# Value products with the V blocks stationary in column tiles, and probabilities divided before they are turned

## The chip, the cores and the metric

The kernel runs on the eight cores of one Trainium2 chip. Each core has TensorE (matmul), VectorE, ScalarE, GpSimd and the queue engine SyncE, and 16 DMA engines. Each core computes one prompt stream of 4096 positions and two of the sixteen sample streams. The metric is the device time, in microseconds, of the slowest core.

## The reference, cut to what matters

One layer: half a SwiGLU, a mixer (windowed attention beside a gMLP), and half a SwiGLU again, with RMS norms around each. The attention part, for 64-query blocks that see their own chunk of 64 keys and two before:

```
s = q k^T / 8 + bias                      (16 query heads, 2 key-value heads, head size 64)
p = softmax([s, sink])[..., :-1]          (the sink adds exp(sink) to the denominator only)
o = p v
merged = sigmoid(ga) * (o @ w_branch_attn) + sigmoid(gb) * (gm @ w_branch_gmlp)
```

## The kernel before, in words

The prompt is cut into 8 tiles of 512 positions. Four stages of the first FFN come first (two tiles at a time), then 8 mixer stages, one for each tile, each followed by an FFN stage whose gate and up products have already been computed inside the mixer. The last mixer also carries the sample rows.

Inside a mixer, `middle_steps` writes out by hand the order in which every engine goes through its steps. It is a loop over h = 0..7. Iteration h begins with the scores of the groups 2h and 2h+1 (`S`; a group is 4 heads of one block of 128 queries against 256 keys). From h = 2 on it has the value products of the pair h-2 (`V`) next. Seven fills follow (eight for h = 0, fourteen for h = 7): large products of 8 matmuls with 512 columns, which belong to other parts of the layer: Q and A and B (ScalarE evicts these), then `FG` and `FU`, the gate and up products of the next FFN (ScalarE takes a tanh of each `FG`, L1366, then VectorE multiplies at L1844; `FU` is evicted by VectorE alone, L1853). These fills keep TensorE at work while the softmax of a pair goes through the other engines. All fills and the gating products `D` rotate over three PSUM banks: a step can start when the step three places before it in the rotation has been evicted (`rot_wait`).

The softmax of a group g: VectorE adds bias to the scores (L1714) and takes the row minimum (`N`, L1723); for blocks u = 0 and 1, that is in iterations of even h, a VectorE instruction on 4 elements (L1708) first writes the sink column. GpSimd adds the sink to the minimum (L1971), ScalarE takes four exponentials (`E`, L1266, with the row sums) and, for a pair, the exponential of the sink (L1274). The unnormalised probabilities stand in `Pb`, two buffers. SyncE's queue then turns each group by a DMA transpose (`P`, L2361, `hbuf<-area`, as `PT` lies in hbuf). `V` (L879) multiplies with the turned probabilities stationary, 128x128, and 64 columns of V moving: 8 matmuls for a group, 16 for a pair, with queries on the rows of the result. For the pair, GpSimd adds row sums and sink term (L1979), VectorE takes the reciprocal (L1730) and multiplies the products by it into `obuf` (`O`, L1736). A second DMA transpose for each group (`T`, L2370, `area<-obuf`) turns `obuf` into `AT`, the moving operand of the branch product after the loop (L1083).

GpSimd also multiplies the gating products (`D`, L1960), merges the two branches after the loop (L1993), and, in the first and third mixer, issues DMAs at its `V` steps that convert weights. SyncE's one queue holds, besides the transposes, the loads of the weight ring (six slots; a piece of a ring is used by two fills), the loads and stores of x, and the transposes of the next stages. Each of its entries can wait on a semaphore and holds back what stands behind it.

## Time and profile before

| | us |
|---|---|
| median of 3 runs (2954.66 to 3387.06) | 3259.47 |
| the profiled execution | 2960.43 |
| its span on core 6, the slowest | 2958.6 |
| TensorE busy, of that span | 2892.1 (98%) |
| VectorE busy | 1367.7 (46%) |
| ScalarE busy | 975.5 (33%) |
| GpSimd busy | 290.3 (10%) |

The profile is of one execution. The engines' busy times add up to more than the span, since they work side by side; what counts is which of them ends last in each stretch. The eight cores took 2942.6 to 2958.6 us in it. The other two of the three runs are longer by 300 and 427 us, while the third, 2954.66 us, agrees with the profiled one to 0.2%.

### The profile page before, as it was taken

The page shows a single profiled execution, that of the slowest core. Times are in us where ns is not written, and L with a number is a line of the kernel's source. Part 1 is how long each engine was busy: PE and PEld are TensorE (multiplying, and loading weights), DVE is VectorE, ACT ScalarE, POOL GpSimd, SP SyncE. Part 2 cuts the span into 40 slices and gives each one's busy share as a digit, 9 for nine tenths or more (in the row PEclk, how much of TensorE's full clock was granted, in tenths as well). Part 3 has the DMA queues.
Part 4 walks back from the last instruction along what each step waited for, and adds up shares of the span by engine and source line. Part 5 has one row for each costly group of instructions (what it writes and reads, how often), then busy time and mean ns, then how long its engine had stood idle before and what let it go on. Part 6 is the DMA issues. An engine that isn't in the chain of part 4 may idle for free.

```text
span 2958.6 us, 48648 instructions; the slowest of 8 cores (2942.6 to 2958.6 us)
## 1 busy us (share of the span) xinstructions
PE 2892.1 (98%) x16060; PEld 1354.3 (46%) x16060; DVE 1367.7 (46%) x2453; ACT 975.5 (33%) x2527; POOL 290.3 (10%) x407
## 2 busy tenths in 40 slices
PE   6999999998999999999999999999999999999998
PEld 3444444444444444444444444444444444444454
DVE  3223232221344654654664564565475465546532
ACT  3202211121225425514523632541551452353221
POOL 1110120110001011010110101101101011010100
PEclk9999999999999999999999999999999999999999
DMA  9997999999888999999788788778887988858663
GB/s 195 218 181 188 230 154 210 190 198 186 258 238 217 233 243 253 231 224 289 179 215 262 208 187 250 242 190 234 260 185 221 282 180 220 244 152 190 205 212 109
DMA packets 515028, 633.30 MB, mean 214 GB/s; under 512 B 305296, under 2 KB 390912, under 8 KB 514656
## 3 DMA queue, kind: packets, MB, share of 16 engines
q1 hardware_dynamic: 413264, 578.01, 73.0%
q0 software_dynamic: 101520, 52.17, 15.9%
q8 instruction: 136, 2.23, 0.3%
q14 instruction: 108, 0.88, 0.1%
HBM read 548.23 MB, written 104.78 MB: 221 GB/s over the span
## 4 chain that ended last, share of the span: by engine, by line
PE 90%; DMA 5%; SPq 2%; ACT 1%; issue 1%; DVE 0%; DVEq 0%; ACTq 0%; POOLq 0%
PE ps L658 55%; PE ps L763 18%; PE ps L1125 4%; PE ps L1083 4%; PE ps L964 4%; DMA ring<-wsc 2%; SPq L2084 1%; PE ps L879 1%; DMA ring<-f1u 1%; PE ps L857 1%; PE ps L707 1%; ACT area L1266 1%; DMA hbuf<-area 1%; DMA x<-xp 1%; DMA hT<-post 1%
## 5 line engine op out<-in xcount | busy, mean ns | idle before, releaser
L658 PE MATMUL ps<-hT,ring 128*128 128x512 bf16 x7264 | 1616.4, 379 | 15.7 <-DMA ring<-wsc 13.7
L658 PEld LDWEIGHTS ps<-hT,ring 128*128 128x128 bf16 x7264 | 695.3, 98 | 828.2 <-issue 24.2
L763 PE MATMUL ps<-ring,area 128*128 128x512 bf16 x2768 | 603.6, 380 | 4.6 <-DVE post L1518 2.6
L763 PEld LDWEIGHTS ps<-ring,area 128*128 128x128 bf16 x2768 | 269.8, 98 | 332.7 <-issue 11.9
L1199 ACT ACTIVATE junk<-ps 128x512 bf16<-128x512 f32 (+1 forms) x198 | 116.3, 594 | 809.7 <-PE ps L763 439.7
L1610 DVE TENSOR_TENSOR area<-ps,sgt 128x512 bf16<-128x512 f32 x220 | 125.3, 589 | 416.6 <-PE ps L658 369.8
L1266 ACT ACTIVATE area<-sgt,nm 128x256 bf16<-128x256 f32 (+1 forms) x512 | 251.0, 494 | 82.0 <-DVE nm L1723 80.6
L1213 ACT ACTIVATE sgt<-ps 128x512 f32<-128x512 f32 x220 | 108.1, 515 | 442.9 <-PE ps L658 419.8
L1518 DVE TENSOR_TENSOR post<-ps,gpoF 128x512 f32<-128x512 f32 x96 | 63.0, 687 | 324.3 <-ACT junk L1199 285.4
L1844 DVE SCALAR_TENSOR_TENSOR post<-post,ps 128x512 f32<-128x512 f32 x176 | 120.0, 685 | 195.4 <-ACT post L1366 195.4
L658 PE MATMUL ps<-area,ring 128*128 128x512 bf16 x864 | 197.9, 382 | 0.0
L1366 ACT ACTIVATE post<-ps 128x512 f32<-128x512 f32 x176 | 103.3, 591 | 249.9 <-PE ps L658 249.9
L1714 DVE TENSOR_TENSOR sgt<-ps,x 128x1024 f32<-128x1024 f32 (+1 forms) x128 | 150.6, 1201 | 72.5 <-PE ps L857 72.5
L1723 DVE TENSOR_REDUCE nm<-sgt 128x4 f32<-128x1028 f32 (+1 forms) x128 | 151.4, 1198 | 0.0
L1853 DVE SCALAR_TENSOR_TENSOR area<-post,ps 128x512 bf16<-128x512 f32 x176 | 117.7, 683 | 34.1 <-PE ps L658 32.7
L658 PEld LDWEIGHTS ps<-area,ring 128*128 128x128 bf16 x864 | 84.1, 98 | 101.4 <-issue 3.8
L1577 DVE SCALAR_TENSOR_TENSOR x<-post,rpost,x 128x1024 f32<-128x1024 f32 x76 | 93.5, 1280 | 77.9 <-DMA x<-x2d 65.3
L1178 ACT ACTIVATE junk<-x 128x1024 bf16<-128x1024 f32 x96 | 101.0, 1053 | 86.4 <-DVE x L1577 47.1
L1971 POOL TENSOR_TENSOR dsk<-nm,sink 128x8 f32<-128x8 f32 x64 | 12.7, 199 | 1123.2 <-DVE nm L1723 1123.2
L1125 PE MATMUL ps<-ring,area 128*128 128x512 bf16 x512 | 112.3, 379 | 0.0
L964 PE MATMUL ps<-ring,hT 128*128 128x512 bf16 x512 | 112.3, 379 | 0.0
L1083 PE MATMUL ps<-area,ring 128*128 128x512 bf16 x512 | 112.3, 379 | 0.0
(202 smaller groups left out, 1898.3 us busy)
## 6 DMA issues: line engine op xcount, KB each, us to landing
ring<-wsc SPq DMA_DIRECT2D x660, 512.0 KB, 4.9
x<-x1d SPq DMA_DIRECT2D x16, 2048.0 KB, 10.4
x<-xp SPq DMA_DIRECT2D x13, 2048.0 KB, 17.9
wsc<-ring SPq DMA_DIRECT2D x33, 512.0 KB, 10.4
x2d<-x SPq DMA_DIRECT2D x32, 512.0 KB, 5.3
yp<-x SPq DMA_DIRECT2D x32, 512.0 KB, 4.6
x1d<-x SPq DMA_DIRECT2D x28, 512.0 KB, 12.0
x<-x2d SPq DMA_DIRECT2D x7, 2048.0 KB, 14.6
```

Of the source, the lines that this page charges most:

```text
L658: ins = e.matmul(out=out, lhsT=ring[:, slot, kc * 256 + lc * 128:kc * 256 + (lc + 1) * 128], rhs=rhs_of(kc), start=(kc == 0), stop=(kc == 7))
L763: ins = e.matmul(out=down_bank(k, i, half, tt), lhsT=act[:, fc, tt * 128:tt * 128 + 128], rhs=ring[:, sd, at + n * 512:at + (n + 1) * 512] ...
L964: ins = e.matmul(out=out, lhsT=hT[:, kc, tt * 128:(tt + 1) * 128], rhs=ring[:, slot, kcl * 512:(kcl + 1) * 512], start=(kc == 0), stop=(kc ...
L1083: ins = e.matmul(out=bank(k, 1, c % 4), lhsT=ring[:, slot, kc * 256 + (c % 2) * 128:kc * 256 + (c % 2 + 1) * 128], rhs=AT[:, kc, :], start ...
L1125: ins = e.matmul(out=down_bank(k, i, half, tt), lhsT=mTsp[:, kc * 64:kc * 64 + 128] if i else mT[:, kc, tt * 128:tt * 128 + 128], rhs=ring ...
L1199: e.activation(out=out[:P, 0:n], in_=down_bank(k, i, half, tt)[:P, 0:n], func=AF.Square, accum_out=pss[:P, half, c:c + 1]).then_inc(S["sqo ...
L1266: ins = e.activation(out=Pb[:, g % 2, h4 * 256 + lo:(h4 + 1) * 256], in_=negS[:, g % 2, h4, lo:256], func=AF.Exp, scale=-1.0, bias=nm[:, u ...
L1610: e.tensor_tensor(out=out, in0=up_at, in1=sg, op=ALU.mult).then_inc(S["act"], up("act", k, i, fc))
L1714: e.tensor_tensor(out=negS[:, g % 2, :, lo:256].rearrange("p (c h) x -> p c h x", c=2), in0=pair.rearrange("p (h c x) -> p c h x", c=2, h= ...
L1723: e.tensor_reduce(out=nm[:, u, 4 * p:4 * p + 4], in_=negS[:, g % 2, :, lo:257], axis=mybir.AxisListType.X, op=ALU.min).then_inc(S["ttr"], ...
L1844: e.scalar_tensor_tensor(out=t2b[:, i % 4, :], in0=t2b[:, i % 4, :], scalar=1.0, in1=rot_bank(k, (kind, i)), op0=ALU.add, op1=ALU.mult).th ...
L1853: e.scalar_tensor_tensor(out=actx[:, i, :], in0=t2b[:, i % 4, :], scalar=0.5, in1=rot_bank(k, (kind, i)), op0=ALU.mult, op1=ALU.mult).then ...
```

## The change

V's blocks become the stationary operand: for a group, two blocks of keys and two key-value heads, each with 128x64 weights, in two column tiles of the array (rows 0 to 63 and 64 to 127 of the result), and 256 columns of turned probabilities moving (2 heads x 128 queries). That is 4 matmuls for a group. The result has features on its rows and queries on its columns, so VectorE copies it straight into `AT`; `obuf`, its DMA transposes and their semaphores are gone.

The division can't be made on that result, where queries lie along the columns. GpSimd makes it on the probabilities before they are turned: a new step `R`, after fill i = 4 of each iteration (i = 5 for h = 0 and 1), in which GpSimd adds the row sums, VectorE takes the reciprocal, and GpSimd multiplies the two groups of the pair, 128x1024 bf16 each, in place. The transposes wait for that product (`psc`), not for the exponentials, and stand later in the order: that of group 2h after fill 6 (before, after fill 3), that of group 2h+1 after fill 0 of the next iteration (before, after fill 6). A third buffer `Pb2` joins `Pb`; the exponentials of a group wait for the transpose of the group three before it (before, two before). The gating steps `D` move: from after fills 4 to 7 of h = 0 and 3 to 6 of h = 1, to after fills 1, 2, 3, 4 and 0, 2, 3, 5.

```diff
+GATING = [(0, 1), (0, 2), (0, 3), (0, 4), (1, 0), (1, 2), (1, 3), (1, 5)]
 def middle_steps(st):
...
-            out += {1: [("N", 2 * h + 1), ("E", 2 * h)], 3: [("E", 2 * h + 1), ("P", 2 * h)],
-                    6: [("P", 2 * h + 1)]}.get(i, [])
+            out += {1: [("N", 2 * h + 1), ("E", 2 * h)], 3: [("E", 2 * h + 1)],
+                    6: [("P", 2 * h)]}.get(i, [])
+            if (h, i) in GATING:
+                out.append(("D", GATING.index((h, i))))
+            if i == (4 if h > 1 else 5):
+                out.append(("R", h))
+            if h and i == 0:
+                out.append(("P", 2 * h - 1))
+            if h == 7 and i == 7:
+                out.append(("P", 15))
...
 # TensorE, values(k, m)
-                    for h4 in range(4):
-                        at = (g % 2) * 256 + h4 * 64
-                        for blk in range(first, 2):
-                            ins = e.matmul(out=bank(k, 0, 0)[:, at:at + 64], lhsT=PT[:, g % 4, 2 * h4 + blk, :],
-                                           rhs=Vaug[:, u + blk, h4 % 2, :], start=(blk == first), stop=(blk == 1))
+                    at = (g % 2) * 256
+                    turned = PT[:, g % 4, :, :].rearrange("p (c h b) q -> p h b c q", c=2, h=2)
+                    for blk in range(first, 2):
+                        for h in range(2):
+                            ins = e.matmul(out=bank(k, 0, 0)[64 * h:64 * h + 64, at:at + 256], lhsT=Vaug[:, u + blk, h, :],
+                                           rhs=turned[:, h, blk, :, :], start=(blk == first), stop=(blk == 1))
...
 # ScalarE, exponentials(k, g)
-                if g >= 2:
-                    w.wait_ge("tp%d" % ((g - 2) % 4), k, g - 2)
+                if g >= 3:
+                    w.wait_ge("tp%d" % ((g - 3) % 4), k, g - 3)
...
 # VectorE
+            def reciprocals(k, m):
+                w.wait_ge("dsum", k, m)
+                if m:
+                    w.wait_ge("psc", k, 2 * m - 1)
+                e.reciprocal(out=rden[:, :, :], in_=dsum[:, :, :]).then_inc(S["den"], up("den", k, m))
             def values(k, m):
-                e.tensor_tensor(out=obuf[:, m % 2, :, :].rearrange("p g (h d) -> p (g h) d", h=4),
...
+                e.tensor_copy(out=AT[:, 2 * p:2 * p + 2, u * 128:(u + 2) * 128].rearrange("p c (g q) -> p c g q", g=2),
+                              in_=bank(k, 0, 0).rearrange("p (g c q) -> p c g q", g=2, c=2)).then_inc(S["obuf"], up("obuf", k, m))
...
 # GpSimd, at its step R (before: dsum alone, at V)
+                        w.wait_ge("den", k, i)
+                        for g in (2 * i, 2 * i + 1):
+                            lo = key_lo(st, group_of(g)[1])
+                            P4 = Pb_of(g).rearrange("p (h x) -> p h x", h=4)[:, :, lo:256]
+                            e.tensor_tensor(out=P4, in0=P4, in1=rden[:, g % 2, :].unsqueeze(2).to_broadcast([128, 4, 256 - lo]),
+                                            op=ALU.mult).then_inc(S["psc"], up("psc", k, g))
...
 # SyncE
-                w.wait_ge("expo", k, g)
+                w.wait_ge("psc", k, g)
...
-            def o_transposes(k, m):
...
```

## Rows read from the trace of the kernel before

**Rows 1.** The page's first part: busy time and share of the span, engine by engine.
```profile
PE 2892.1 (98%) x16060; PEld 1354.3 (46%) x16060; DVE 1367.7 (46%) x2453; ACT 975.5 (33%) x2527; POOL 290.3 (10%) x407
```
**Rows 2.** The waits of PE: us in total, times, longest us.
```profile
PE ps L658 <- DMA ring<-wsc: 13.7, 5, 8.2
PE ps L879 <- DMA hbuf<-area: 4.8, 1, 4.8
PE ps L887 <- ACT area L1349: 3.7, 6, 0.7
```
**Rows 3.** The timeline of PE, fourth mixer, start of h = 5: start, duration, instruction.
```profile
1704.40 0.64 PE L879 MATMUL ps<-Vaug,hbuf 128*128 128x64 bf16 x16
1704.88 12.25 PE L658 MATMUL ps<-hT,ring 128*128 128x512 bf16 x56
```
**Rows 4.** The timeline of PE, around two batches in column tiles (L806), sample rows.
```profile
829.24 0.81 PE L763 MATMUL ps<-ring,area 128*128 128x512 bf16 x3
829.98 1.06 PE L806 MATMUL ps<-ring,area 128*64 128x256 bf16 x16
830.98 1.90 PE L763 MATMUL ps<-ring,area 128*128 128x512 bf16 x8
...
2936.09 1.94 PE L806 MATMUL ps<-ring,area 128*64 128x256 bf16 x32
2937.96 2.33 PE L791 MATMUL ps<-ring,area 128*128 128x512 bf16 x10
```
**Rows 5.** Groups by line of GpSimd: busy us, mean ns of one, idle before.
```profile
L1993 POOL TENSOR_TENSOR area<-sgt,post 128x512 bf16<-128x512 f32 x64 | 78.9, 1266 | 174.1 <-DVE sgt L1880 173.7 <-DVE x L1804 0.5
L1960 POOL TENSOR_TENSOR area<-post,area 128x512 bf16<-128x512 f32 x64 | 73.9, 1155 | 116.8 <-DVE post L1777 116.8
...
L2009 POOL TENSOR_TENSOR gpre<-gpre,area 64x1024 f32<-64x1024 f32 x1 | 2.3, 2348 | 0.0
```
**Rows 6.** The timelines of DVE and of POOL, first mixer, start of h = 2.
```profile
937.55 0.75 DVE L1777 SCALAR_TENSOR_TENSOR post<-ps,lnc,tab 128x512 f32<-128x512 f32 x1 [1.20 <-PE ps L887]
938.89 0.73 DVE L1708 SCALAR_TENSOR_TENSOR sgt<-nsink 128x4 f32<-128x4 f32 x1
...
938.45 1.15 POOL L1960 TENSOR_TENSOR area<-post,area 128x512 bf16<-128x512 f32 x1 [0.80 <-DVE post L1777]
```
**Rows 7.** Timelines of ACT, PE and DVE, fourth mixer, end of h = 3, h = 4.
```profile
1688.10 0.20 ACT L1274 ACTIVATE esx<-dsk 128x8 f32<-128x8 f32 x1
...
1691.68 6.64 PE L658 MATMUL ps<-hT,ring 128*128 128x512 bf16 x30
...
1692.18 0.16 DVE L1708 SCALAR_TENSOR_TENSOR sgt<-nsink 128x4 f32<-128x4 f32 x1
...
1695.72 0.68 DVE L1844 SCALAR_TENSOR_TENSOR post<-post,ps 128x512 f32<-128x512 f32 x1
```
**Rows 8.** Timelines of DVE and PE, fourth mixer, end of h = 5, h = 6.
```profile
1715.93 1.29 DVE L1844 SCALAR_TENSOR_TENSOR post<-post,ps 128x512 f32<-128x512 f32 x2 [2.53 <-ACT post L1366]
1717.91 0.16 DVE L1708 SCALAR_TENSOR_TENSOR sgt<-nsink 128x4 f32<-128x4 f32 x1
...
1719.12 0.16 DVE L1708 SCALAR_TENSOR_TENSOR sgt<-nsink 128x4 f32<-128x4 f32 x1
...
1721.45 0.68 DVE L1853 SCALAR_TENSOR_TENSOR area<-post,ps 128x512 bf16<-128x512 f32 x1
...
1718.08 8.15 PE L658 MATMUL ps<-hT,ring 128*128 128x512 bf16 x37
```
**Rows 9.** DMA issues: transposes, times, median us from issue to landing.
```profile
hbuf<-area SPq DMA_TRANSPOSE x128, 4.9
area<-obuf SPq DMA_TRANSPOSE x128, 3.8
```
**Rows 10.** The chain that ended last, third mixer, before its last value products.
```profile
1257.97 16.55 DMA hbuf<-area
```
**Rows 11.** The timeline of ACT, fourth mixer, h = 6: the first exponential of group 13.
```profile
1724.79 0.50 ACT L1266 ACTIVATE area<-sgt,nm 128x256 bf16<-128x256 f32 x1
```

More of the change, by code:

```diff
@@ L29 @@
         "kv kcopy vcopy kvst u ugelu gvp gv gelu bn lnx vnr vn q qcopy "
-        "score tta ttr dsk dsks expo esx pv den dsum obuf ga tga gb tgb gat gadd gm carry "
+        "psc score tta ttr dsk dsks expo esx pv den dsum obuf ga tga gb tgb gat gadd gm carry "
         "bg ba t1 t2 mg mgs lp ld setup "
@@ L210, in middle_steps @@
             out.append(fill.pop(0))
-            out += {1: [("N", 2 * h + 1), ("E", 2 * h)], 3: [("E", 2 * h + 1), ("P", 2 * h)],
-                    6: [("P", 2 * h + 1)]}.get(i, [])
+            out += {1: [("N", 2 * h + 1), ("E", 2 * h)], 3: [("E", 2 * h + 1)],
[8 more added lines that the diff above has]
+                out.append(("P", 15))
             if h >= 2 and i == 2:
                 out.append(("O", h - 2))
-            if h >= 2 and i == 4:
-                out.append(("T", h - 2))
-            if h == 0 and i >= 4:
-                out.append(("D", i - 4))
-            if h == 1 and 3 <= i < 7:
-                out.append(("D", i + 1))
             if h == 7:
-                out += {6: [("V", 6)], 7: [("O", 6)], 9: [("T", 6)], 13: [("V", 7), ("O", 7)]}.get(i, [])
+                out += {6: [("V", 6)], 7: [("O", 6)], 13: [("V", 7), ("O", 7)]}.get(i, [])
     assert not fill
-    out += [("G", 0), ("G", 1), ("T", 7)] + [("G", c) for c in range(2, 8)]
+    out += [("G", c) for c in range(8)]
     if not st.rider:
@@ L338, in build_program @@
         junk = sb("junk", [128, 2, 512], BF16)
-        obuf = sb("obuf", [128, 2, 2, 256], BF16)
+        Pb2 = sb("Pb2", [128, 1024], BF16)
         xsb = sb("xsb", [64, D], F32)
@@ L1087, in branch @@
                         ins.then_inc(S["ba"], up("ba", k, 0, c))
-                for g in range(8, 12):
-                    w.wait_ge("to%d" % (g % 4), k, g)
+                w.wait_ge("obuf", k, 5)
                 for c in range(4):
                     branch(c, 0, 6)
-                for g in range(12, 16):
-                    w.wait_ge("to%d" % (g % 4), k, g)
+                w.wait_ge("obuf", k, 7)
                 for c in range(8):
@@ L1724, in minima @@
                                 op=ALU.min).then_inc(S["ttr"], up("ttr", k, g))
+            def reciprocals(k, m):
[3 more added lines that the diff above has]
+                e.reciprocal(out=rden[:, :, :], in_=dsum[:, :, :]).then_inc(S["den"], up("den", k, m))
             def values(k, m):
                 p, u = group_of(2 * m)
-                w.wait_ge("dsum", k, m)
-                e.reciprocal(out=rden[:, :, :], in_=dsum[:, :, :]).then_inc(S["den"], up("den", k, m))
                 w.wait_ge("pv", k, 2 * m + 1)
-                w.wait_ge("den", k, m)
-                if m >= 2:
-                    w.wait_ge("to%d" % ((2 * m) % 4), k, 2 * m - 4)
-                    w.wait_ge("to%d" % ((2 * m + 1) % 4), k, 2 * m - 3)
-                e.tensor_tensor(out=obuf[:, m % 2, :, :].rearrange("p g (h d) -> p (g h) d", h=4),
-                                in0=bank(k, 0, 0).rearrange("p (h d) -> p h d", h=8),
-                                in1=rden[:, :, :].rearrange("p g h -> p (g h)").unsqueeze(2).to_broadcast([128, 8, 64]),
-                                op=ALU.mult).then_inc(S["obuf"], up("obuf", k, m))
+                if m == 0:
+                    w.wait_ge("gat", k, 0, 7)
+                e.tensor_copy(out=AT[:, 2 * p:2 * p + 2, u * 128:(u + 2) * 128].rearrange("p c (g q) -> p c g q", g=2),
+                              in_=bank(k, 0, 0).rearrange("p (g c q) -> p c g q", g=2, c=2)).then_inc(S["obuf"], up("obuf", k, m))
             def rider_scores(k, s):
@@ L1863, in mixer @@
                         w.wait_ge("bg", k, 0, i)
+                        w.wait_ge("obuf", k, 7)
                         e.scalar_tensor_tensor(out=t2b[:, i, :], in0=tgb[:, i, :], scalar=1.0, in1=rot_bank(k, ("G", i)),
@@ L2360, in p_transpose @@
                     w.wait_ge(hT_sem(k + 1, 0), k + 1, 0)
-                e.dma_start_transpose(out=PT[:, g % 4, :, :], in_=Pb[:, g % 2, 0:1024]).then_inc(S[name], up(name, k, g, by=16))
-            def o_transposes(k, m):
-                w.wait_ge("obuf", k, m)
-                if m == 0:
-                    w.wait_ge("gat", k, 0, 7)
-                for g in (2 * m, 2 * m + 1):
-                    p, u = group_of(g)
-                    name = "to%d" % (g % 4)
-                    e.dma_start_transpose(out=AT[:, 2 * p:2 * p + 2, u * 128:(u + 1) * 128], in_=obuf[:, m % 2, g % 2, :]).then_inc(
-                        S[name], up(name, k, g, by=16))
+                e.dma_start_transpose(out=PT[:, g % 4, :, :], in_=Pb_of(g)).then_inc(S[name], up(name, k, g, by=16))
             for tt in range(4):
```

16 lines of the change are left out of this document (10 added, 6 removed).

## The prediction

> **What bounds the kernel now.** The first part of the page [rows 1] says TensorE: 2892.1 of 2958.6 us, no other engine over half. The list of PE's waits [rows 2] says how tight that is: in all eight mixers together it waits 4.8 us for a turned group and 3.7 us for evictions around the gating steps. So nothing outside TensorE can give back more than these few microseconds and part of the 13.7 us for weights, whereas every instruction that makes TensorE longer, and every eviction that comes too late for the three-bank rotation, is added to the time. The timeline of one iteration [rows 3] shows the rest: 16 value matmuls, then 56 of the fills without a gap. I therefore ask two things: what a pair's value products cost TensorE in either form, and what the new GpSimd work delays.
>
> **TensorE.** The old form takes 1704.88 - 1704.40 = 0.48 us for a pair [rows 3]: 16 starts 0.03 apart. The new form has 8 matmuls of 256 columns in two column tiles. The kernel already has such matmuls, L806 [rows 4]: 16 of them take 1.00 us up to the next full-array matmul, 32 take 1.87 us. So 16 more cost 0.87, 0.109 for each two, which run side by side, and 0.13 goes for changing the tiling. Eight cost 4 x 0.109 + 0.13 = 0.57 us: 0.09 more than now, 64 pairs, 5.5 us. The V steps of pairs 6 and 7 stand between full-array fills, where today nothing changes; there the way in costs too. L763's third start is 829.24 + 2 x 0.216 = 829.67, and L806 follows 0.31 later in place of 0.216: 0.09 x 16 = 1.5 us. Together **+7 us** (bounds +3, if the drains hide in those that the scores already cause, and +29, see the third rival).
>
> **GpSimd and the small VectorE instruction.** New are 128 multiplies of 128x1024 in place. The nearest rows [rows 5]: 2.35 us for 1024 elements of a row in place (f32, 64 partitions); 1.16 and 1.27 us for 512, doubled 2.3 and 2.5. I take 2.35, between 2.1 and 2.6; bf16 on both sides and the broadcast reciprocal are in no row. 300 us more on an engine busy for 290 is no bound by itself, as a pair has 4.7 in its 13.2 us. But GpSimd gets in VectorE's way at one place. In [rows 6] the 4-element L1708 takes 0.73 us in place of 0.16 [rows 7]: it starts at 938.89 and ends at 939.62, when the L1960 that GpSimd began at 938.45 is over (939.60). L1708 reads two operands from SBUF; the L1714 behind it, one from PSUM, is not lengthened. The Trainium skill, SBUF — State Buffer, section Who interferes with whom, says the same of the port: a VectorE instruction with two SBUF inputs and a GpSimd instruction that reads SBUF exclude each other for the whole instruction, whichever came first; by it the multiplies hold L1708 as below, and without it this term would be nought and the sum 2970.
>
> Today GpSimd is idle when most L1708 come. After the change the two multiplies fall on them, in each iteration of even h (odd ones have no L1708). Worked out in the fourth mixer, with 0.15 us from engine to engine (L1777 ends at 938.30, L1960 begins at 938.45 [rows 6]) and 0.2 for a small instruction [rows 7]:
> - h = 4 [rows 7]: the sink exponential ends at 1688.30; sum, reciprocal and three hops, 0.85, lead to 1689.15. The multiplies run to 1691.5 and 1693.85. L1708, due at 1692.18, ends at 1693.85 in place of 1692.34: 1.5 late, and so is all behind it in VectorE's order, among it the L1844 that frees the first fill's bank: 1696.40 becomes 1697.9, for TensorE 1698.05. The fourth fill wants that bank at 1691.68 + 3 x 1.73 = 1696.86. **TensorE stands 1.2 us.**
> - h = 6 [rows 8]: here the reciprocal stands behind an L1844 that waits for ScalarE, until 1716.6, so the multiplies run from 1716.95 to 1719.3 and 1721.65. The first L1708 (due 1717.91) is held to 1719.3, the second, 1.2 later, to 1721.65: 2.4 late in place of 1719.28. The L1853 that frees the first bank ends at 1724.5, not 1722.13; wanted at 1718.08 + 5.18 = 1723.26. **1.4 us.**
> - h = 2: its R comes behind a gating multiply, and the first fills are evicted by ScalarE, which has more room: I take 0, at most 1.
>
> That is 2.6 us for each mixer, **+21 us** for eight; from 0 (if L1708 slips in ahead each time, or the slack is larger elsewhere) to +45 (if it loses against both multiplies each time).
>
> **The chain to the value products.** A pair's two multiplies end 2.2 us (h = 3) or 3.6 us (h = 5) after the first fill of the next iteration has begun, at 1691.68 and 1718.08 [rows 7, 8]. A transpose lands 4.9 us after its issue [rows 9], so group 11 is there at some 1726.6 to 1728; an iteration takes 1718.08 - 1704.88 = 13.2 us, so its V comes at 1704.40 + 2 x 13.2 = 1730.8 [rows 3]. Group 10 lands at 1719.3 + 4.9 = 1724.2, just ahead of the exponentials of group 13, which must wait for it and start at 1724.79 today [rows 11], later afterwards. Both are hidden by 3 and 0.6 us or more, in quiet mixers. In the third mixer the last transpose took 16.55 us [rows 10] and made the 4.8 us of PE's wait; it is now queued one fill, 1.73 us, later. There and in the first mixer, where weights are still being converted, I add **+3 us** (from -5, if the load falls with the removed transposes, to +10).
>
> **SyncE, and what costs nothing.** 128 issues of `obuf` transposes, landing in 3.8 us [rows 9], leave SyncE's queue and the DMA engines; no wait of PE named them, so nothing is gained but a little room. What stays is held longer: SyncE stands at P(2h) until the multiply ends, some 2 us, and at P(2h+1) as long again, with ring loads behind it. A ring piece serves two fills, 3.46 us, and five more are loaded: 17 us of cover against the delay plus a landing. If it were gone, each load would cost these 2 us. VectorE's copy into `AT` has as many elements as the multiply it replaces; the reciprocal only moves; the branch product's wait for a DMA becomes one for that copy, with eight fills of cover either way. The gating steps come earlier, where they find ScalarE at the exponentials of group 0 rather than of 1; their waits are 3.7 us in all [rows 2] and I leave them so, from -4 to +8.
>
> **The sum.** 2960.4 + 7 + 21 + 3 = 2991, say **2990 us**. It stands against the profiled execution, 2960.43 us, which is 9% under the median of the three runs shown (3259.47): two of those were 300 and more above it, and I forecast for executions like the profiled one. About 2% (59 us) is what a measurement of this kernel can tell from no change.
>
> **The rivals.**
> *Hidden, 2960 to 2970 (chance 0.22).* The multiplies miss L1708 or the delay is absorbed, and only TensorE's 7 us are left. For it: the slack before the fourth fill is 1696.86 - 1696.40 = 0.46 in h = 4 but 1.1 in h = 6, and a reciprocal some 0.5 us later or earlier changes who meets whom. Against it: both multiplies together are 4.7 us wide, and two L1708 1.2 us apart must pass.
> *Slower by over 2%, 3020 to 3100 (0.13).* The GpSimd multiply is much longer than 2.35. Its place is the same: each microsecond more of it ends the second multiply 2 us later, so both stalls grow by 2, and h = 2 joins. 59 us less 10 is 6.1 for each mixer in place of 2.6, so it decides from 3.2 us on; at 4.2 the stalls are some 11 for a mixer, 3060, and E and V begin to wait for their transposes as well. Against it are all three rows of GpSimd; for it, that no row has bf16 on both inputs' side with a broadcast.
> *Column tiles one after the other, about 3015 (0.04).* Eight matmuls at 0.109 are 0.87 us and not 0.44: +28. Against it: L806's pairs. The Trainium skill, TensorEngine Tiling (Array Packing), Restrictions, says that column tiling switches the fast weight load off; if eight loads in line set the pace it would come out like this. L806 has as many loads as matmuls and keeps its 0.109 for two [rows 4].
> *Not slower, 2935 to 2955 (0.05).* The DMA load was what held TensorE for 13.7 + 4.8 us [rows 2], and fewer transposes free it. Against it: only 4.8 of that is a turned group's, once.
> The forecast, 2970 to 3015, has 0.56.
>
> **The range.** From 2955, which holds the hidden case and a part of the last, to 3035, which holds the forecast's upper bounds and the beginning of the slow case. Over 2% slower is above 3020: 0.13 and the forecast's tail, 0.15. Over 2% faster is below 2901: 0.02 at most, as TensorE's own work alone is 2892.
>
> **What would show it.** L879's group: about half as many matmuls, 0.57 us from its first start to the next fill. GpSimd's multiply near 2.35 us, two in a row, beginning 1 us after L1274. L1708's longest at 1 to 2.3 us in even h and unchanged in h = 0; then a wait of PE's L658 for VectorE's L1844 or L1853 at the fourth fill of h = 4 and h = 6, 1.2 and 1.4 us. If PE shows no such wait the second term was wrong; if it waits for `hbuf<-area`, the chain was; if the multiply takes over 3.2, the first slow rival holds.

## The result, and the profile after

Median of five runs 2977.49 us (2976.78 to 2980.08), against 2948.36 to 2954.66 for the kernel before, run beside it: **1.0092, 95% interval 1.0079 to 1.0106, some 27 us slower**. The profiled execution took 2976.78 us, 16 more than the profiled one of before.

In some executions, of either kernel, the cores of one die or of both show a lower granted clock and take longer; the comparisons here leave these out, the two long ones behind the 3259.47 us given ahead of the prediction among them, and where the only profile is of such an execution, the cores of the other die are read.

One name is wrong ahead of the result. The prediction calls the stage of [rows 10], 1110 to 1359 us on core 6, the "third mixer", and the introduction says that weights are converted in the "first and third mixer". It is the **second** mixer; the code counts the FFN stages between them. "Fourth mixer" for [rows 3, 7, 8, 11] is right.

The first part of the page of after (busy us, share of the span, instructions) and, from its third part, the queue that carries transposes and loads:

```profile
PE 2908.0 (98%) x15556; PEld 1344.5 (45%) x15556; DVE 1389.0 (47%) x2453; ACT 978.0 (33%) x2527; POOL 526.4 (18%) x536
...
q1 hardware_dynamic: 376400, 569.61, 68.2%
```

Against [rows 1] TensorE has 504 instructions fewer and is busy 16 us longer; GpSimd works 236 us more. The DMA engines carry 478,159 packets in place of 515,028. The waits of PE, slowest core (us in total, times, longest us):

```profile
PE ps L888 <- DMA hbuf<-area: 14.4, 2, 8.3
...
PE ps L896 <- ACT area L1339: 4.7, 6, 0.8
PE ps L666 <- DMA ring<-wsc: 3.9, 1, 3.9
...
PE ps L666 <- DVE post L1854: 1.3, 2, 1.0
```

Lines have moved: L888 is the old L879, L666 the old L658, L896 the old L887, L1854 the old L1844, and the sink column L1708 is L1715. Beside [rows 2], the wait for turned groups rose from 4.8 to 14.4 us, and the wait for L1854, which the second term of the prediction lives on, is 1.3 us in all, 1.0 of it behind the start of the last mixer.

The wait for weights, 13.7 us in [rows 2] and 3.9 here, can't be compared so, as most of it lies ahead of the first mixer, where the change does nothing. The kernel before, core 6, from 0 to 869 us and then from 867 us to the end:

```profile
PE ps L658 <- DMA ring<-wsc: 11.4, 3, 8.2
```

```profile
PE ps L658 <- DMA ring<-wsc: 2.4, 2, 1.5
```

The 3.9 us after lie wholly ahead of the first mixer.

The same by stage, as a mean over the eight cores, worked out from the first start of the key-value product L940 (before: L931) of each mixer in the trace:

| us | before | after | difference |
|---|---|---|---|
| start of the first mixer | 867.5 | 857.3 | -10.2 |
| first mixer | 240.1 | 247.0 | +6.9 |
| second mixer | 241.9 | 249.5 | +7.6 |
| mixers three to six together | 958.2 | 964.4 | +6.2 |
| seventh | 240.6 | 242.4 | +1.8 |
| eighth, with the rest | 401.9 | 404.6 | +2.7 |

The six rows add up to +15.0; the mean of the eight spans differs by 15.1. Nothing of the change lies ahead of the first mixer, and before with one edit (e4 below) starts it at 859.0: the profiled execution of before had started late, 5.8 of the 10.2 us by longer waits of TensorE for its ring of weights (14.0 against 8.2 us there, as a mean over the cores). Without that row the change costs **25.2 us**, which is what the runs say. It is in two parts: 14.5 us in the two mixers in which weights are converted, and a small even loss everywhere else, some 1.6 us for a mixer and 2.7 in the last stage.

**The even part.** PE's timeline, fourth mixer, at h = 5 and 6:

```profile
1711.41 0.63 PE L888 MATMUL ps<-hbuf,Vaug 128*64 128x256 bf16 x8
1711.97 12.26 PE L666 MATMUL ps<-hT,ring 128*128 128x512 bf16 x56
1724.16 0.61 PE L865 MATMUL ps<-kbd,area 64*128 64x256 bf16 x8
1724.70 0.63 PE L888 MATMUL ps<-hbuf,Vaug 128*64 128x256 bf16 x8
```

A pair takes 1711.97 - 1711.41 = 0.56 us up to the next fill, not 0.48 [rows 3], and the iteration of h = 5 13.29, not 13.20; those of h = 4 and h = 6 take 13.47 and 13.57. Then the lock, here the timelines of POOL and DVE in h = 4:

```profile
1695.18 0.20 POOL L1991 TENSOR_TENSOR dsum<-den,esx 128x8 f32<-128x8 f32 x1 [3.46 <-ACT esx L1281]
1695.90 3.74 POOL L1997 TENSOR_TENSOR area<-area,rden 128x1024 bf16<-128x1024 bf16 x2 [0.52 <-DVE rden L1738]
...
1698.32 0.69 DVE L1854 SCALAR_TENSOR_TENSOR post<-post,ps 128x512 f32<-128x512 f32 x1 [1.72 <-ACT post L1373]
1698.93 0.74 DVE L1715 SCALAR_TENSOR_TENSOR sgt<-nsink 128x4 f32<-128x4 f32 x1
1699.58 1.21 DVE L1721 TENSOR_TENSOR sgt<-ps,x 128x1024 f32<-128x1024 f32 x1
```

L1715 is held until the second multiply ends (1699.64), 0.74 us in place of 0.16 [rows 7]. In mixers two to seven four of the eight are held: one in h = 2 (0.91 us), one in h = 4 (0.74) and two in h = 6 (0.88 and 0.80). The longest of the run, in the last mixer, takes 1.77. By groups (busy us, mean ns of one | idle before):

```profile
L1997 POOL TENSOR_TENSOR area<-area,rden 128x1024 bf16<-128x1024 bf16 (+1 forms) x88 | 163.0, 1863 | 33.3 <-DVE rden L1738 33.3
...
L1715 DVE SCALAR_TENSOR_TENSOR sgt<-nsink 128x4 f32<-128x4 f32 x64 | 33.1, 516 | 0.0
```

A multiply is 1.87 us (3.74 for two), not 2.35. So the second one ends 1 us earlier than I had it, and in these mixers L1715 is held for 0.6 to 0.75 us more than its 0.16 and makes what is behind it late by about that much, not by 1.5 or 2.4.

**The two mixers with conversions.** The timelines of POOL and of SyncE's queue and the last step of the chain, second mixer, at the end of the loop:

```profile
1258.03 1.89 POOL L1997 TENSOR_TENSOR area<-area,rden 128x1024 bf16<-128x1024 bf16 x1
1259.87 2.88 POOL L1947 DMA_DIRECT2D wsc<-f2d  x4
...
1260.64 2.51 SPq L2378 DMA_TRANSPOSE hbuf<-area  x1
...
1260.64 18.33 DMA hbuf<-area
```

And the timeline of POOL in the kernel before, at the same place:

```profile
1253.03 0.71 POOL L1936 DMA_DIRECT2D wsc<-f2d  x1 [0.32 <-issue]
...
1261.58 2.16 POOL L1936 DMA_DIRECT2D wsc<-f2d  x3 [0.31 <-issue]
```

In the new order GpSimd has nothing to wait for at its `V` steps, as the row sums have moved to `R`. So the four conversions of V6, V7 and the end of the loop leave together, right behind the last multiply and so together with `P15`, the transpose of group 15 (in the first mixer it is two). Before, they left in two parts, one 5 us ahead of `P15` and three from 3.6 us behind it on [rows 10]. On the eight cores `P15` takes 11.2 to 16.1 us in the first mixer and 12.7 to 18.3 in the second, from issue to landing; before, 6.7 to 8.2 and 6.0 to 8.4, with one exception, the 16.55 us of [rows 10] on core 6. There the conversions left at about the same distances from `P15` as on the other cores, so that one late landing is not explained by them, and its cause stays open.

### The profile page after: what moved, and what is told of

Its sections match the earlier page's. It is cut to its first block, busy times and chain, and to the rows that moved or that the text cites. A ratio compares the mean times of both kernels' runs of the same rounds, so it can differ in the third digit from the quotient of the medians.

```text
span 2975.3 us, 47419 instructions; the slowest of 8 cores (2954.7 to 2975.3 us)
## 1 busy us (share of the span) xinstructions
PE 2908.0 (98%) x15556; PEld 1344.5 (45%) x15556; DVE 1389.0 (47%) x2453; ACT 978.0 (33%) x2527; POOL 526.4 (18%) x536
## 2 busy tenths in 40 slices
DMA packets 478159, 624.82 MB, mean 210 GB/s; under 512 B 268432, under 2 KB 354048, under 8 KB 477792
## 3 DMA queue, kind: packets, MB, share of 16 engines
q1 hardware_dynamic: 376400, 569.61, 68.2%
## 4 chain that ended last, share of the span: by engine, by line
PE 93%; DMA 4%; ACT 1%; issue 1%; DVE 1%; SPq 0%; DVEq 0%; POOL 0%; ACTq 0%; POOLq 0%
PE ps L666 58%; PE ps L771 19%; PE ps L1132 4%; PE ps L1092 4%; PE ps L973 4%; DMA ring<-wsc 1%; PE ps L888 1%; DMA hbuf<-area 1%; PE ps L865 1%; PE ps L715 1%; DMA ring<-f1g 1%; PE ps L940 0%; DMA x<-xp 0%; PE ps L896 0%; ACT area L1273 0%
## 5 line engine op out<-in xcount | busy, mean ns | idle before, releaser
L666 PE MATMUL ps<-hT,ring 128*128 128x512 bf16 x7264 | 1621.9, 379 | 9.5 <-DMA ring<-wsc 3.9
L666 PEld LDWEIGHTS ps<-hT,ring 128*128 128x128 bf16 x7264 | 692.9, 98 | 832.5 <-issue 35.1
L771 PE MATMUL ps<-ring,area 128*128 128x512 bf16 x2768 | 603.0, 379 | 2.2 <-DVE area L1499 1.1
L771 PEld LDWEIGHTS ps<-ring,area 128*128 128x128 bf16 x2768 | 269.0, 98 | 330.5 <-issue 10.0
L666 PE MATMUL ps<-area,ring 128*128 128x512 bf16 x864 | 200.5, 386 | 0.0
L1854 DVE SCALAR_TENSOR_TENSOR post<-post,ps 128x512 f32<-128x512 f32 x176 | 120.2, 683 | 159.7 <-ACT post L1373 159.7
L1273 ACT ACTIVATE area<-sgt,nm 128x256 bf16<-128x256 f32 (+1 forms) x352 | 172.5, 493 | 38.2 <-DVE nm L1730 37.4
L1997 POOL TENSOR_TENSOR area<-area,rden 128x1024 bf16<-128x1024 bf16 (+1 forms) x88 | 163.0, 1863 | 33.3 <-DVE rden L1738 33.3
L1983 POOL TENSOR_TENSOR dsk<-nm,sink 128x8 f32<-128x8 f32 x64 | 12.7, 198 | 805.6 <-DVE nm L1730 805.6
L666 PEld LDWEIGHTS ps<-area,ring 128*128 128x128 bf16 x864 | 84.7, 99 | 105.2 <-issue 9.0
## 6 DMA issues: line engine op xcount, KB each, us to landing
x1d<-x SPq DMA_DIRECT2D x28, 512.0 KB, 11.4
x<-x2d SPq DMA_DIRECT2D x7, 2048.0 KB, 12.7
```

What stands on the lines that cost most here:

```text
L666: ins = e.matmul(out=out, lhsT=ring[:, slot, kc * 256 + lc * 128:kc * 256 + (lc + 1) * 128], rhs=rhs_of(kc), start=(kc == 0), stop=(kc == 7))
L771: ins = e.matmul(out=down_bank(k, i, half, tt), lhsT=act[:, fc, tt * 128:tt * 128 + 128], rhs=ring[:, sd, at + n * 512:at + (n + 1) * 512] ...
L1273: ins = e.activation(out=Pb_of(g)[:, h4 * 256 + lo:(h4 + 1) * 256], in_=negS[:, g % 2, h4, lo:256], func=AF.Exp, scale=-1.0, bias=nm[:, u, ...
L1854: e.scalar_tensor_tensor(out=t2b[:, i % 4, :], in0=t2b[:, i % 4, :], scalar=1.0, in1=rot_bank(k, (kind, i)), op0=ALU.add, op1=ALU.mult).th ...
L1997: e.tensor_tensor(out=P4, in0=P4, in1=rden[:, g % 2, :].unsqueeze(2).to_broadcast([128, 4, 256 - lo]), op=ALU.mult).then_inc(S["psc"], up( ...
```

## The experiments

**e1: the sink columns written early**, all of them ahead of a pair of multiplies.

```diff
-                if u < 2:
+                if g < 2:
                     (sink column, L1715)
...
+                if g % 4 == 3 and g < 15:      # behind the row minimum of group g
+                    for b in range(2):
+                        (both sink columns of the next two groups)
```

> The changed kernel with one thing moved: for groups after the first four, VectorE writes the sink columns right after the row minimum of the last group of the four heads before, where GpSimd does not multiply, and no longer at the start of the even iterations. Theory of the prediction, port: in the changed kernel these 4-element instructions take 0.74 to 0.91 us in place of 0.16 because a GpSimd multiply is running, and that is what makes iterations h = 4 and h = 6 0.18 and 0.28 us longer than the others (13.47 and 13.57 against 13.29 us). Then they are 0.16 again, all iterations 13.29, a quiet mixer stage 240.6 us in place of 241.1, and the time 2974 in place of 2977.5. Rival, the two iterations are longer for another reason (the reciprocal that VectorE waits for): the instructions get short but the iterations stay at 13.47 and 13.57, and the time at 2977.5.

1.0089 [1.006, 1.0118], 2977.66 us: the total did not fall to the 2974 of the theory, and alone it can't show 5 us, as the first two mixers and the start scatter by more. The stages show it. The quiet mixers went from 241.1 to 240.6 and 240.7, the seventh from 242.4 to 241.7, the last stage from 404.6 to 402.7. The groups of DVE:

```profile
L1735 DVE SCALAR_TENSOR_TENSOR sgt<-nsink 128x4 f32<-128x4 f32 x48 | 6.2, 172 | 2.6
L1715 DVE SCALAR_TENSOR_TENSOR sgt<-nsink 128x4 f32<-128x4 f32 x16 | 2.5, 156 | 0.0
```

33.1 us in these instructions have become 8.7, and all iterations of a quiet mixer take the same 13.29 us again. The stages from the third mixer on gain 4.4 us: 1.8 in four, 0.7 and 1.9 in the last two. In the first two mixers a gain can't be seen under their spread of 242.8 to 253.9; at 0.5 for each, as in the quiet ones, it is an estimate of some **5 us in all, not 21**.

**e2: the division left out**; the transposes wait for the exponentials, and the probabilities stay undivided.

```diff
-                        for g in (2 * i, 2 * i + 1): (GpSimd's two multiplies)
...
-                w.wait_ge("psc", k, g)
+                w.wait_ge("expo", k, g)
```

> The changed kernel without GpSimd's 128 multiplies (the division is left out); the turned groups wait for the exponentials, at the new places in SyncE's order. Theory, late multiply: in the first two mixers the turned probabilities come late for the value products (14.4 us of waiting on the slowest core; these stages take 243 to 252 us in place of 240 to 243) because the transpose is issued only when the multiply has ended. Then the waits go, the first two mixers take 241 us each, the quiet ones 240.5, and the time is 2957 to 2960. Rival, place and traffic: the transposes are late by their new place in the queue and by the DMAs that convert weights in just these two mixers, and the multiply has no part in it. Then the first two mixers stay at 245 to 250 us and only some 4 us go with the sink columns: 2973.

1.0092 [1.0063, 1.0121]: **no gain from dropping 236 us of GpSimd work.** The quiet mixers are at 240.6 to 240.8, about as in e1, and the first two still 245.7 to 252.8 on cores 4 to 7. The timelines of POOL and of SyncE's queue and the chain, core 4, second mixer:

```profile
1251.92 2.90 POOL L1945 DMA_DIRECT2D wsc<-f2d  x4 [0.93 <-DVE rden L1736]
...
1255.97 4.04 SPq L2371 DMA_TRANSPOSE hbuf<-area  x1
...
1255.97 17.29 DMA hbuf<-area
```

The loss isn't that the multiplies end late. It stays as long as the four conversions leave with the last transposes.

**e3: all 17 conversions of the loop behind the first mixer's merge**, issued at once.

> The changed kernel with the 17 DMAs that GpSimd issues at its V steps of the first two mixers, to convert weights, all moved behind the merge of the first mixer. Theory, traffic: transposes land late where these DMAs share the DMA engines with them. Then the first two mixers' loops run like the others, no wait for a turned group is left, and the two stages sum up to some 482 us in place of 498: 2961, plus whatever the moved DMAs cost the weight loads behind the first mixer (0 to 5 us). Rival, late multiply alone: traffic or not, the transpose is issued too late, and the waits of 5 to 14 us stay: 2975 to 2980.

1.0305 [1.0249, 1.0361], 3045.53 us. The first mixer takes 241.0 us on seven cores and 241.7 on one: with no conversions in its loop its loss is gone. The second takes 305 to 331. The waits of PE, core 0:

```profile
PE ps L666 <- DMA ring<-wsc: 49.8, 9, 13.2
...
PE ps L973 <- DMA ring<-wsc: 8.4, 3, 5.3
```

The weights come too late there: in the second mixer TensorE waits 50 to 53 us for them on every core. In the same mixer its granted clock fell, from 1.00 in the one before to 0.84 on the mean on core 0 and 0.91 on core 4, and back to 0.99 and 1.00 in the next; cores 0 to 3 took 328 to 331 us and cores 4 to 7 305 to 311. The busy times of the engines by stretch, core 0, second mixer (behind those of PE, PEld, DVE, ACT and POOL stands the granted clock):

```profile
1100.00:1428.00 328.00, 275.11 (x1218) 119.27 (x1242) 136.47 (x237) 96.71 (x255) 58.36 (x58) 0.84 0.85 192
```

Without conversions beside it `P15` lands in 4.1 to 5.7 us. That the traffic is the cause in the first mixer is borne out; that it can be moved for 0 to 5 us was wrong by over 70, as the second mixer alone is 77 us over a quiet one.

**e4: the column tiles alone**, in the kernel before. The multiply into `obuf` and its DMA transposes stay as they were, so what reaches the branch product has rows and columns exchanged.

> The kernel before with the value products alone in the new form: V stationary in two column tiles, 4 matmuls for a group; all the rest, the multiply into obuf and the second transposes too, is as before, so the attention's output is not the reference's. Theory, TensorE: a pair costs 0.57 us in place of 0.48, and 0.09 more where it stands between full-array fills, so each quiet mixer takes 0.9 us more (240.4 in place of 239.5) and the time is 7 us over the kernel before, 2961. Rival, hidden: the drains cost nothing beyond those of the scores: 2956 or less, quiet mixers at 239.8. Rival, tiles in line: 2982.

1.0017 [0.9992, 1.0043], an interval that leaves out the tiles in line (2982) but holds both the theory and the hidden rival, so the mixers decide. Quiet mixers 240.4 us on most cores, +0.9 to 239.5, as expected and not 239.8; the first two 240.5 to 245.0. **TensorE's term stands: 0.9 us for a mixer, 7 in all.**

**e5: the conversions of V6, V7 and the end wait for group 15 to have landed**, in the changed kernel.

```diff
-                        if k == FIRST_M + 2 or k == FIRST_M and i:
+                        if i < 6 and (k == FIRST_M + 2 or k == FIRST_M and i):
                             convert_some(1)
-                if k == FIRST_M + 2:
-                    convert_some(2)
+                if k in (FIRST_M, FIRST_M + 2):
+                    w.wait_ge("tp3", k, 15)
+                    convert_some(4 if k > FIRST_M else 2)
```

> The changed kernel; of the weight-converting DMAs only those after the last V steps are touched: the two (first mixer) and four (second) that GpSimd issues in a burst right behind its last multiply now wait until the mixer's last turned group (group 15) has landed. Theory, burst: in the changed kernel GpSimd waits for nothing at its V steps any more, so these DMAs leave together at the moment at which the last group's transpose is issued, and it lands 16 to 18 us later; TensorE then stands 5 to 8 us before the last value products of each of the two mixers. Then that wait is gone, the first two mixer stages fall from 243-251 and 245-252 us to some 241 to 244 each, and the time from 2977.5 to 2965. Rival, load in general: the ring loads and the earlier conversions are enough to make a transpose late that is issued only 10 us before its use: the stages keep 3 us or more over the quiet 241.1, and the time stays over 2970.

1.0066 [1.0052, 1.008], 2967.96 us, between the 2965 of the theory and the 2970 of the rival: 7 to 8 us of the 27 are back. On cores 0 to 3 `P15` lands in 4.2 to 5.8 us in both mixers, from the same place in the order as in the changed kernel. The first mixer takes 241.0 to 243.9, the second 241.1 to 249.6, on two of the four cores over the 244 of the theory. What is left there has another name. The timeline of POOL and the waits of PE, core 1:

```profile
1252.68 1.89 POOL L1997 TENSOR_TENSOR area<-area,rden 128x1024 bf16<-128x1024 bf16 x1
1261.25 2.89 POOL L1947 DMA_DIRECT2D wsc<-f2d  x4 [6.67 <-DMA hbuf<-area]
...
PE ps L666 <- DMA ring<-wsc: 5.1, 3, 2.4
PE ps L771 <- DMA ring<-wsc: 4.7, 1, 4.7
```

Now it is ring loads that come late: in the second mixer core 1 waits 5.7 us for them (the 4.7 of L771 and 1.0 of the 5.1; the rest of the 5.1 lies ahead of the first mixer), where the changed kernel waits 0 to 0.3.

**e6: e1 and e5 together.**

> The two edits together: the sink columns written early and the last conversions waiting for the last turned group. If both causes are what they seem, they add up: quiet mixers 240.65 us, the first two at 241 to 243, the time 2961 to 2962, some 7 us over the kernel before, which is TensorE's tiling term alone. Rival, something else is left: 2968 or more.

1.0048 [1.0029, 1.0067], 2962.52 us. Mixers three to six 962.6 us together; means of the first two 242.5 and 243.4. In the stages the gains of e1 and e5 add up: the quiet mixers are those of e1, the first two near those of e5 (241.9 and 245.3 on its cores 0 to 3).

**e7: e5's edit in the kernel before.**

> The kernel before with the same edit to the conversions: those of the last V steps of the first two mixers wait for the turned group 15. Theory, burst: the kernel before has the same trouble in a small way, its second mixer takes 239.5 to 248.8 us over the cores; then it is 239.5 to 240.5 on every core and the time of the slowest core falls by 2 to 4 us, to 2950. Rival: the spread comes from elsewhere, and nothing moves by more than 1 us.

1.0026 [0.9994, 1.0058]: no gain. The second mixer takes 240.0 to 249.4 us. The waits of PE, core 1:

```profile
PE ps L658 <- DMA ring<-wsc: 6.2, 4, 2.4
...
PE ps L763 <- DMA ring<-wsc: 2.7, 1, 2.7
```

4.5 of the 6.2 us lie ahead of the first mixer, 4.5 us of both lines together in the second. `P15` lands in 4.2 to 5.2 us on all cores, and yet the theory's 239.5 to 240.5 did not come: TensorE waits 2.4 us for weights in the second mixer, as a mean over the cores, and had waited 0.9.

**e8: a group's multiply in four instructions of 128x256.**

> The changed kernel with each GpSimd multiply of 128x1024 cut into four of 128x256, one for each head. Theory, held for the whole instruction: VectorE's 4-element instruction waits for the end of the GpSimd instruction that runs, so it takes at most 0.16 + 0.5 in place of 0.74 to 0.91 us, and the iterations h = 4 and h = 6 lose most of their 0.18 and 0.28 us: quiet mixers 240.7 to 240.9 in place of 241.1, unless the four instructions are so much longer together (4 x 0.6 = 2.4 against 1.87) that it is given back. Rival, GpSimd's traffic slows it whatever the instruction: it stays at 0.7 to 0.9 us.

Groups of POOL and of DVE, different shapes apart, and the timeline of DVE in h = 4 of the fourth mixer, core 0:

```profile
L1998 POOL TENSOR_TENSOR area<-area,rden 128x256 bf16<-128x256 bf16 x340 | 196.6, 612 | 32.9 <-DVE rden L1738 32.9
...
L1715 DVE SCALAR_TENSOR_TENSOR sgt<-nsink 128x4 f32<-128x4 f32 x64 | 13.6, 213 | 0.0
...
1700.08 0.46 DVE L1715 SCALAR_TENSOR_TENSOR sgt<-nsink 128x4 f32<-128x4 f32 x1
```

GpSimd needs 4 x 0.61 = 2.4 us for a group in place of 1.87, and yet L1715 is held less, 213 ns on the mean and not 516, and the quiet mixers of cores 0 to 3 are 240.6 and 240.7 (one 241.0), as in e1. The L1715 shown ends at 1700.54, 0.02 us behind the multiply that ran (1699.91 to 1700.52), while the next one runs from 1700.48. VectorE is let in at the end of the instruction that is running: how long one instruction is decides, not how long GpSimd works. This, with e1, is also what the Trainium skill, SBUF — State Buffer, section Who interferes with whom, says of the shared port, an exclusive lock between VectorE's second input and GpSimd; the runs agree, 0.16 us against 0.74 to 0.91.

**e9: e1, and each of the conversions of the V steps waits for the value products of the pair before.** It was to spread the burst.

```diff
                         if k == FIRST_M + 2 or k == FIRST_M and i:
+                            if i:
+                                w.wait_ge("pv", k, 2 * i - 1)
                             convert_some(1)
```

> The changed kernel with two edits: the sink columns are written early (as in e1), and at its value steps GpSimd issues a weight conversion only once the value products of the pair before are through, as the kernel before did through its row sums. All 17 conversions stay where they are in the order; only the burst at the end of the loop is spread out again. Theory (it is the burst right behind the last multiply that slows the last transposes): P14 and P15 leave as in the changed kernel, a fill later than before, but land in some 5 to 10 us; the first two mixers take 240.6 to 245 us on most cores, TensorE's waits for hbuf<-area go to 5 us or less and there are no more waits for weights than in the changed kernel; ratio to the kernel before 1.003 to 1.006, that is 2958 to 2967 us. Rival (the later place of P14 and P15 does it, whatever GpSimd issues): the first two mixers stay at 243 to 252 us, the time at 2973 to 2979, as in e1. In e6, where the last conversions waited for group 15 itself, 2963 was measured with 3 to 5 us of waits for weights; if those are the price of waiting too long, this kernel is the faster of the two by 2 to 4 us.

There is no ratio for this kernel; the first two mixers of cores 0 to 3 took 243.1 to 256.5 us. The edit did not do what it was for. The timelines of POOL and of SyncE's queue and the chain, core 1, second mixer:

```profile
1250.82 1.90 POOL L2003 TENSOR_TENSOR area<-area,rden 128x1024 bf16<-128x1024 bf16 x1
1252.65 2.87 POOL L1953 DMA_DIRECT2D wsc<-f2d  x4
...
1253.43 2.04 SPq L2386 DMA_TRANSPOSE hbuf<-area  x1
...
1253.43 13.64 DMA hbuf<-area
```

V6 stands behind `R` of h = 7 in GpSimd's own order, so that its wait was over when GpSimd got to it, and the four still leave together. The rival's number was met, but this run doesn't test the rival; it says only, once more, that a burst with `P15` means 11 to 18 us for `P15`. What speaks against the rival, the later place of `P14` and `P15`, is e5: the same place, and 4.2 to 5.8 us.

**e10: e1, and the gating steps back in their old places.**

> The changed kernel with the sink columns early (as in e1) and the eight gating steps back in the places of the kernel before. Read from the length of the undisturbed mixers three to eight alone. Theory (their new places cost the 0.2 us a mixer that is left between e1, 240.6 to 240.7, and e4, 240.4): 240.4, and TensorE's waits at L896 for ScalarE fall from 4.7 us to about 3.7. Rival (the rest is the later transposes or the reciprocal's place): 240.6 stays.

On cores 0 to 3, mixers four to six: 240.4 us (the third 240.5), as the theory had it; the wait of L896 was 4.3 us in seven waits on core 0, not 3.7. So the new places of the gating steps cost **0.2 us for a mixer**. It is that wait: in the list of PE's waits in the fourth mixer alone, its entry in after and then in e10 (core 0) is

```profile
PE ps L896 <- ACT area L1339: 0.8, 1, 0.8
```

```profile
PE ps L896 <- ACT area L1356: 0.6, 1, 0.6
```

and it was 0.6 us in the kernel before as well.

**e11: everything mended.** e10, and the conversion of V6 issued at `R` of h = 7 ahead of the multiplies; the last one (first mixer) or three (second) wait for group 15.

```diff
                     elif kind == "R":
+                        if i == 7 and k in (FIRST_M, FIRST_M + 2):
+                            convert_some(1)
...
+                if k in (FIRST_M, FIRST_M + 2):
+                    w.wait_ge("tp3", k, 15)
+                    convert_some(3 if k > FIRST_M else 1)
```

> The changed kernel with everything mended that the runs so far point to: sink columns early (e1), gating steps in the places of the kernel before (e10), and of the conversions at the end of the loop in the first and second mixer the sixth value step's issued at R of h = 7, ahead of GpSimd's two multiplies, and only the last one (first mixer) or three (second mixer) waiting for group 15 to have landed. e9 has shown why this is the edit to make: there the conversions of V6 and V7 still left together, 0 to 1.5 us before or after P15, as both steps stand behind the multiplies in GpSimd's order, and P15 took 11 to 18 us as in the changed kernel. Theory: P15 lands in 4 to 7 us, mixers three to six take 240.4 (e10), the first two 240.4 to 244 us on most cores with fewer waits for weights than the 3 to 4 us of e6; 1.0025 to 1.0045 to the kernel before, 2957 to 2963 us, against 1.0048 in e6. Of what is left, 0.9 us a mixer is the column tiles' own (e4). Rival (the weights' own lateness, not the number of conversions that wait, makes the rest of e6's loss): 1.004 to 1.006 and the same 3 to 4 us of waits for weights.

**1.0035 [1.002, 1.005]**, 2957.07 to 2964.3 us. The timelines of POOL and of SyncE's queue, core 3, second mixer:

```profile
1249.21 0.71 POOL L1953 DMA_DIRECT2D wsc<-f2d  x1 [0.32 <-issue]
...
1254.92 1.90 POOL L2005 TENSOR_TENSOR area<-area,rden 128x1024 bf16<-128x1024 bf16 x1
1266.23 2.16 POOL L1953 DMA_DIRECT2D wsc<-f2d  x3 [9.42 <-DMA hbuf<-area]
...
1257.53 3.38 SPq L2387 DMA_TRANSPOSE hbuf<-area  x1
```

`P15` lands in 5.5 to 8.5 us over the cores, more than the 4 to 7 of the theory; mixers three to six take 961.9 us together, the first two 242.0 and 243.4 on the mean. Of the 25 us of the change this leaves about 10, and 7 of them are the column tiles. Theory and rival are not told apart, as their ranges overlap: the first two mixers are where they were in e6 (242.5 and 243.4), TensorE waits 1.4 us for weights in the second one, as a mean over the cores, where it was 1.9 in e6, and the gain on e6, 1.3 thousandths, lies inside both intervals. On core 4 the second mixer still took 251.0 us, with 5.5 us of waits for weights and 2.0 for a turned group. No version beat the kernel before.

## Why the prediction was right or wrong

The sum was 2960.4 + 7 + 21 + 3, +31 us. The runs show +27, the stages +25. That the total is near is **not** a merit of the working but luck: two of the three terms were mis-sized, in opposite directions. The time itself, 2991 against 2977.49, is 13.5 too high, and 8 of these stand in the base: the profiled 2960.4 had started late, and the three runs of the kernel before kept for the ratio have a mean of 2952.3.

| term | predicted | measured | from |
|---|---|---|---|
| TensorE, column tiles | +7 | +7 | e4: 0.9 us for a mixer |
| sink column held by GpSimd | +21 | +5 | after less e1 by stage: 4.4, and an estimate for the first two mixers |
| turned groups late, first and second mixer | +3 (-5 to +10) | +11 | stages: 14.5 less 1.6 for each of the two |
| gating steps | 0 (-4 to +8) | +1.5 | e10: 0.2 us for a mixer, times eight |

**TensorE** was right, in size and in working: 0.56 us for a pair where I had 0.57, and for pairs 6 and 7, with the way in, iterations of 12.75 us where before they were 12.56. The 0.04 rival, tiles one after the other, is out: the iteration grew by 0.09 us and not by 0.44.

**The second term failed in its size; the mechanism is the one described.** L1715 is held in h = 4 and h = 6 of each mixer, by the multiplies, and until they end; it is held in h = 2 too, where it costs TensorE nothing, as forecast. Put 1.87 us for 2.35 into the prediction's own lines: in h = 4 the second multiply ends at 1689.15 + 3.74 = 1692.89 and not at 1693.85, L1708 is 0.55 late and not 1.5, and 0.24 us are left for TensorE; in h = 6 two multiplies end at 1716.95 + 3.74 = 1720.69, 1.41 late, and 0.43 is left. That is 0.67 us for a mixer, 5 in all; the trace has 13.47 and 13.57 us for these iterations against 13.29, 0.46 in all. The failing step is "I take 2.35, between 2.1 and 2.6". The row for it, L2009 [rows 5], had f32 on both sides; I wrote that no row had bf16 on both sides, and yet ended the bounds at 2.1 and worked out only what a slower multiply would do. The 5 us lie inside the term's own bounds of 0 to 45, but their lower end was put down to other causes (L1708 slipping in ahead, or a larger slack), not to a shorter multiply. Since TensorE feels only what is over its slack, and both multiplies lie ahead of it, half a microsecond in one instruction was worth a factor of four in the term. The wait named as its mark, L666 for VectorE, was there, 1.3 us in two on the slowest core, not 21; the list leaves out the 0.2 and 0.3 us of h = 4 and h = 6 in the quiet mixers.

**The third term failed in its size, just above its bound of +10** on the mean, and by more on core 3: 250.6 + 252.4 less 482.0 before and 3.2 for the even part is 18 us. The prediction had named the sign of it: if PE waits for `hbuf<-area`, the chain was wrong, and it waits 14.4 us. I had counted `P15` as one fill later and priced the rest with 3 us. The step that failed is the one left out: the row sums leave GpSimd's `V` steps, and with them the only wait that held the conversions there. Nor did I look at which DMAs stand around `P15` in the mixers with conversions. In every kernel where two or four conversions left with `P15` (after, e1, e2, e8, e9, e10) it took 10 to 19 us and TensorE stood; without them (e3) it took 4 to 6, where they left after it had landed (e5, e6) 4 to 7, with one kept 8 to 12 us ahead of it (e11) 5.5 to 8.5, and the first mixer was back at 241 to 244 us, but for 246.6 on one core of e6; dropping the late multiply (e2) changed nothing. That the burst is the cause in the changed kernel is shown by both sides. Not shown is how the engines share it out, nor why the kernel before had one landing of 16.55 us. The Trainium skill, DMA: Bandwidth & Descriptors, section Queues, rings and completion order, says that a DMA engine takes turns, packet by packet, among the queues that have work for it; a transpose that slows from 5 to 18 us beside four conversions agrees with that, but no run here separates it from another reason.

**What was put at nothing.** Fewer transposes did lower the hardware queue's share, from 73.0% to 68.2%, but there was next to nothing to win by it. Prediction and "not slower" rival read the 13.7 us of [rows 2] as waits in the mixers; 11.4 of them lie ahead of the first. From the first mixer on, the waits for weights went from 1.0 us to nothing, as a mean over the cores. The exponentials behind the transpose of three groups before, SyncE's longer holds and the copy into `AT` show in no wait of PE: in the fourth mixer the only one listed is L896's. The quiet mixers close: 239.5 + 0.9 (e4) + 0.5 (e1) + 0.2 (e10) = 241.1, as measured.

**The rivals.** "Hidden", 2960 to 2970, named L1708 missed as its condition; instead it was met, and cost little. Had the conversions kept their times, its number would have come out: e5 changes nothing else and takes 2967.96. "GpSimd much slower" is out: 1.87 us, not 3.2.

## What to carry to other kernels

When a step is moved, list what its waits had been timing for others on the same engine: DMAs issued behind it go out when the engine gets there, and a burst of them beside a transfer on the critical path costs more than the moved work itself. Where a stall is the part of a delay that exceeds a slack, bound it from both sides of the instruction's duration; an error of a fifth in that became a factor of four. And build the total from stages and not from two spans: here a late start of one profile hid 10 of 25 us. The same holds for a total in a list of waits: ask in which stage it lies before crediting a change with it.

## What the chip showed that I had not expected

- GpSimd's in-place multiply of 128x1024 bf16 with a broadcast f32 operand takes 1.87 us, four of 128x256 take 2.4; the f32 one of [rows 5] 2.35 for rows of as many elements, on half the partitions.
- VectorE's 4-element instruction gets the port at the end of the GpSimd instruction that is running, even where GpSimd has another ready behind it (e8: 213 ns on the mean beside runs of four to eight multiplies, in place of 516).
- A DMA transpose of one group landed in 3 to 7 us in the quiet mixers (median 4.0 to 4.3 on cores 3 and 0) and `P15` in 10 to 19 beside two to four converting DMAs of GpSimd.
- 17 conversions issued at once made TensorE wait 50 to 53 us for weights in the mixer behind them (e3, all cores), and in that mixer its mean granted clock was 0.84 on core 0 and 0.91 on core 4, against 1.00 in the one before.
